# Sink attention on one Trainium2 core: the sink as a 129th score column, masks by complementary selects on GpSimd, a scale folded into the rotation tables, and a rotation moved

## The chip, the core and the metric

The kernel runs on one core of one Trainium2 chip. The core has five engines that work side by side and are ordered only by semaphores: TensorE (matmuls, called PE in the profile, with PEld for its weight loads), VectorE (DVE), ScalarE (ACT), GpSimd (POOL) and SyncE (SP), whose queue issues most transfers. TensorE writes to PSUM; VectorE and ScalarE read and write both memories; GpSimd works on SBUF alone. The metric is the time of one execution in device microseconds, as the median of several runs.

## The reference, cut to what matters

Two decoder layers work on 1024 positions of 1024 channels, float32. Layer 0 mixes tokens by pooling; after it one K/V with 4 heads of 64 is projected. Layer 1 projects queries (16 heads of 64), rotates them, and attends to that K/V in bands of 128 queries by 256 keys, with a learned sink for each head:

```python
def sliding_window_sink_attention(q, k, v, sinks):
    ...
    scores = jnp.einsum('bnqkgd,bnskd->bnkgqs', qb, kb).astype(jnp.float32) * (HEAD_DIM ** -0.5)
    diff = qpos - kpos
    valid = (diff >= 0) & (diff < WINDOW) & (kpos >= 0)     # WINDOW = 128
    scores = jnp.where(valid[None, :, None, None], scores, NEG_INF)
    ...
    probs = jax.nn.softmax(jnp.concatenate([scores, sink], axis=-1), axis=-1)[..., :-1]
    out = jnp.einsum('bnkgqs,bnskd->bnqkgd', probs.astype(v.dtype), vb)
    return out.reshape(b, s, N_HEADS * HEAD_DIM)
```

Around it stand RMS norms before and after each part, a SwiGLU of width 2816 and a gated per-layer embedding in each layer.

## The kernel before

Every large product is made of three matmuls: an operand is cut into a high part that TensorE takes at its fast float32 form and a rest ("hi" and "lo" in the names; cut_hi runs on ScalarE, cut_lo on VectorE). The program is one block of code for each engine, written out by hand; an engine runs its own list in order, and each wait stands in that list. So an instruction that waits holds up all that is behind it on its engine.

The stretch that the change touches lies between the K/V projection and layer 1's output projection. It has three parts.

**Query projection, 16 steps.** Step n makes 128 channels by 512 positions in PSUM bank 4 + n % 4. ScalarE copies it to SBUF (`q_copy`, tile q_raw, two buffers), the SyncE queue moves its 32-row groups past each other by four transfers (`q_swap`), and VectorE multiplies by the cosine table (`q_times_cos`) and, when the swapped copy is there, by the sine table and adds (`q_rotated`, two instructions, L1620 and L1622; counted in q_rot). The swapped copy goes to tmp, or for the steps from 12 on to H, a region that is free then. LAST_Q is step 15. From step 8 on the first scores and softmaxes are woven in.

**Attention, 32 steps** (STEPS_A; 8 query blocks by 4 K/V heads, 4 query heads each). For step n:

- TensorE: `turn_probs(n)` (four 128 x 128 transposes of the probabilities, L1756), `scores(n + 4)` (four heads by 256 keys, L1668, into one of two pairs of PSUM banks), `values(n - 1)` (L1806). scores(m) waits for the exponentials of m - 2 (at_probs), turn_probs(n) for the normed probabilities of n (at_normed) and both parts of n - 2, values(n) for both parts of n (at_pt_even, at_pt_odd).
- VectorE: a sum and a reciprocal for step n + 1 (L1727, L1733), for step n + 3 the merge of the two key blocks (`softmax_select`, L1687), its row maximum (L1693), the shift by the sink (L1700, L1703), and then `probs_before(n)` (L1778), which multiplies the turned probabilities by a mask. Since each query sees exactly 128 keys, of which key c lies in the earlier block where c > r and in its own block where c <= r, the merge puts them into one block of 128 columns; after the transpose the block is parted again into an earlier and an own part, for the two V blocks.
- ScalarE: `softmax_exp(n + 2)` (L1717 for the sink, four L1719 with their sums), `att_out(n - 2)` (L1816), `probs_copy(n)` (L1784, from PSUM to pt, two buffers: tmp and pt1; pt1 lies where q_raw lay).
- GpSimd: `softmax_norm(n + 1)` (L1745) and `probs_own(n)` (L1789, a select in place); behind step 16 o_first_hi and behind step 18 o_first_lo, which cut the first block of the output for its projection.

A step of each engine's list is one turn of its loop `for n in range(STEPS_A)`. In the list of VectorE the last rotation, q_rotated(LAST_Q), stands first, ahead of probs_before(0). In the last three steps VectorE also cuts blocks of the output weight w_o (o_cut_lo, L295).

**Output projection.** `o_pe_first` (blocks k = 0 and 1 ahead of turn_probs(31), the others behind values(31)) and then seven more tiles of positions.

## Time and profile before

| what | us |
|---|---|
| time of the runs: median of 3 (lowest, highest) | 1962.84 (1960.97, 1962.97) |
| the profiled execution: its own time | 1963.9 |
| its span, first to last instruction | 1962.2 |
| TensorE busy in the span | 1904.3 (97%) |
| VectorE busy | 1403.6 (72%) |
| ScalarE busy | 897.3 (46%) |
| GpSimd busy | 453.1 (23%) |
| mean granted clock of TensorE, as a share of full speed | 0.995 |

The busy times are sums over the whole span, and the stretch of attention has shares of its own. A matmul's end is modelled, so that starts are to be read rather than ends. Times in the rows below count from the first instruction of the span.

### The profile page before, as it was taken

Reading aid. Unit: us, or ns where it says so; the run is one execution under the profiler, and the core shown is the slowest. Engines: PE = TensorE matmul, PEld = TensorE weight load, DVE = VectorE, ACT = ScalarE, POOL = GpSimd, SP = SyncE. Lnnn points to the kernel's source line nnn. Section 1 sums busy time; section 2 is a strip of 40 time slices with the busy share of each in tenths; the row PEclk is TensorE's granted clock in tenths of the full one; section 3 lists DMA queues with packets and bytes.
Section 4 is the critical chain, followed back from the end, with each engine's and each line's share of the span. In section 5 each row is a group of like instructions: output and inputs, shape, how many; then the busy total and the mean of one; then the engine's idle time right before and its main releaser. Section 6 shows DMA issues by size and latency. Waiting matters only on the chain.

```text
span 1962.2 us, 28148 instructions
## 1 busy us (share of the span) xinstructions
PE 1904.3 (97%) x9006; PEld 1559.1 (79%) x9006; DVE 1403.6 (72%) x2198; ACT 897.3 (46%) x1766; POOL 453.1 (23%) x480
## 2 busy tenths in 40 slices
PE   7899999999999999999988999999999999999998
PEld 7778888888888878888855687888888888888787
DVE  4987777777777786564579658777777777777863
ACT  6744444444444454342267545444444444444631
POOL 2312222212222221010035211212222222222310
PEclk9999999999999999999989999999999999999999
DMA  5333322233333250354330213233333223235201
GB/s 201 108 97 100 94 91 86 76 105 91 103 92 91 88 200 29 132 209 134 88 111 2 70 38 123 73 105 91 103 91 92 86 76 102 91 107 179 95 31 67
DMA packets 228488, 193.75 MB, mean 99 GB/s; under 512 B 13248, under 2 KB 205120, under 8 KB 228416
## 3 DMA queue, kind: packets, MB, share of 16 engines
q1 hardware_dynamic: 224144, 188.63, 30.3%
q10 hardware_dynamic: 4272, 4.21, 0.7%
q8 instruction: 40, 0.66, 0.1%
q14 instruction: 32, 0.26, 0.0%
HBM read 163.43 MB, written 16.78 MB: 92 GB/s over the span
## 4 chain that ended last, share of the span: by engine, by line
PE 85%; DVE 9%; issue 2%; ACT 2%; DMA 1%; POOL 1%; SPq 0%; POOLq 0%; DVEq 0%; ACTq 0%
PE ps L833 14%; PE ps L835 14%; PE ps L834 14%; PE ps L319 7%; PE ps L321 7%; PE ps L320 7%; PE ps L932 7%; PE ps L930 7%; PE ps L931 7%; PE ps L395 1%; DVE small L1693 1%; PE ps L638 1%; DVE ps L1687 1%; DVE small L1700 1%; DVE w_ple_gate_lo L295 1%
## 5 line engine op out<-in xcount | busy, mean ns | idle before, releaser
L1255 DVE TENSOR_TENSOR H<-H,ps 128x512 f32<-128x512 f32 x496 | 328.0, 686 | 112.7 <-PE ps L932 111.0
L1117 POOL TENSOR_TENSOR s_raw<-s_raw,a_raw 128x512 f32<-128x512 f32 x66 | 87.5, 1328 | 766.2 <-DVE s_lo L1168 651.0
L833 PE MATMUL ps<-t_hi,s_hi 128*128 128x512 f32 x528 | 206.3, 391 | 7.2 <-DVE t_lo L1267 4.2
L834 PE MATMUL ps<-t_lo,s_hi 128*128 128x512 f32 x528 | 205.5, 389 | 0.0
L835 PE MATMUL ps<-t_hi,s_lo 128*128 128x512 f32 x528 | 205.4, 389 | 0.0
L1006 ACT ACTIVATE m<-ps 128x512 f32<-128x512 f32 x44 | 26.4, 600 | 263.8 <-PE ps L835 261.4
L833 PE MATMUL ps<-b_hi,a_hi 128*128 128x512 f32 x352 | 137.2, 390 | 0.0
L834 PE MATMUL ps<-b_lo,a_hi 128*128 128x512 f32 x352 | 137.1, 389 | 0.0
L835 PE MATMUL ps<-b_hi,a_lo 128*128 128x512 f32 x352 | 136.9, 389 | 0.0
L930 PE MATMUL ps<-wd_hi,d_ab_hi 128*128 128x512 f32 x336 | 130.7, 389 | 0.0
L931 PE MATMUL ps<-wd_lo,d_ab_hi 128*128 128x512 f32 x336 | 130.7, 389 | 0.0
L932 PE MATMUL ps<-wd_hi,d_ab_lo 128*128 128x512 f32 x336 | 130.7, 389 | 0.0
L833 PEld LDWEIGHTS ps<-t_hi,s_hi 128*128 128x128 f32 x528 | 99.1, 188 | 30.4 <-DVE t_lo L1267 5.8
L835 PEld LDWEIGHTS ps<-t_hi,s_lo 128*128 128x128 f32 x528 | 99.1, 188 | 20.7
L834 PEld LDWEIGHTS ps<-t_lo,s_hi 128*128 128x128 f32 x528 | 99.1, 188 | 20.3
L984 ACT ACTIVATE s_hi<-s_raw 128x512 fp32r<-128x512 f32 x132 | 82.8, 627 | 56.4 <-DVE s_raw L1117 56.4
L1168 POOL TENSOR_TENSOR a_lo<-a_raw,a_hi 128x512 fp32r<-128x512 f32 x60 | 80.9, 1349 | 114.4 <-ACT a_hi L984 114.4
L319 PE MATMUL ps<-w_ple_gate_hi,xt_hi 128*128 128x512 f32 x256 | 101.5, 397 | 1.5 <-DVE w_ple_gate_lo L295 0.8
L321 PE MATMUL ps<-w_ple_gate_hi,xt_lo 128*128 128x512 f32 x256 | 99.8, 390 | 0.0
L320 PE MATMUL ps<-w_ple_gate_lo,xt_hi 128*128 128x512 f32 x256 | 99.7, 389 | 0.0
L947 ACT ACTIVATE ps<-ps 128x512 f32<-128x512 f32 x88 | 51.2, 582 | 97.6 <-PE ps L932 90.8
L1161 DVE TENSOR_TENSOR wd_lo<-wd_raw,wd_hi 128x1024 fp32r<-128x1024 f32 x88 | 91.8, 1085 | 0.0
(298 smaller groups left out, 4936.4 us busy)
## 6 DMA issues: line engine op xcount, KB each, us to landing
a_raw<-in_w_ff_gate SPq DMA_DIRECT2D x88, 256.0 KB, 2.9
a_raw<-in_w_ff_up SPq DMA_DIRECT2D x88, 256.0 KB, 3.0
s_raw<-in_w_ff_up SPq DMA_DIRECT2D x88, 256.0 KB, 2.9
s_raw<-in_w_ff_gate SPq DMA_DIRECT2D x88, 256.0 KB, 3.0
wd_raw<-in_w_ff_down SPq DMA_DIRECT2D x44, 512.0 KB, 4.3
residual_spill<-H SPq DMA_DIRECT2D x24, 512.0 KB, 2.9
raw<-in_w_ple_gate SPq DMA_DIRECT2D x16, 512.0 KB, 5.0
back<-residual_spill SPq DMA_DIRECT2D x16, 512.0 KB, 5.2
```

The lines of the kernel that those rows point to most:

```text
L319: pe.matmul(out_, lhs[0], rhs[0], start=first, stop=False)
L320: pe.matmul(out_, lhs[0], rhs[1], start=False, stop=False)
L321: return pe.matmul(out_, lhs[1], rhs[0], start=False, stop=last)
L833: pe.matmul(ps[:, bank, :], w[0], x[0], start=fresh and k == 0, stop=False, skip_group_check=not fresh)
L834: pe.matmul(ps[:, bank, :], w[0], x[1], start=False, stop=False, skip_group_check=not fresh)
L835: last = pe.matmul(ps[:, bank, :], w[1], x[0], start=False, stop=k == 3, skip_group_check=not fresh)
L930: pe.matmul(ps[:, bank, :], a[0], wd_hi[:, b, :], start=fresh, stop=False, skip_group_check=not fresh)
L931: pe.matmul(ps[:, bank, :], a[0], wd_lo[:, b, :], start=False, stop=False, skip_group_check=not fresh)
L932: pe.matmul(ps[:, bank, :], a[1], wd_hi[:, b, :], start=False, stop=True, skip_group_check=not fresh).then_inc(F["down"], 1)
L1117: eng.tensor_tensor(form_raw(name), W_RAW[name][:, :, :], form_raw(other) if other != "A21" else W_RAW["A21"][:, :, :], op).then_inc(summe ...
L1161: dve.tensor_tensor(wd_lo[:, slots, :], wd_raw[:, slots, :], wd_hi[:, slots, :].bitcast(F32), ALU.subtract).then_inc(F["wd"], 1)
L1255: dve.tensor_tensor(dst, dst, src, ALU.add).then_inc(F["summed"], 1)
```

## The change

The scale 64 ** -0.5 is put into the query's rotation tables, so that scores come out scaled. The merge goes the other way: the own block is written into the earlier block where c <= r (for the first block of positions the earlier block is first filled with a large negative number where c > r, by one more instruction). That leaves the own block's columns free, and the sink is copied into the first of them, which lies behind the merged block as its 129th column. The row maximum, negated, is then taken over 129 columns, and the exponentials run over 129 columns, with the sums that they accumulate: the sum holds the sink's term. So two small instructions for the shift, one for the sink's exponential and one for its sum go, and one small copy comes. probs gets rows of 256 columns for each head.

VectorE's multiplication `probs_before` goes; GpSimd makes both parts of the turned probabilities from ScalarE's copy in `probs_part`: a select into the earlier part, a wait for it, and the select in place of before.

q_rotated(LAST_Q) moves in VectorE's list from the front of the attention loop to the end of its step 1, behind the softmax maximum of step 4. The copies of query steps 14 and 15 go to a free part of H and no longer to q_raw, so that pt1 is free after q_rotated(13).

```diff
-        "turned_cos": np.tile(np.cos(turned_angle), (4, 1)),
-        "turned_sin": np.tile(np.concatenate([-np.sin(turned_angle), np.sin(turned_angle)]), (2, 1)),
-        "mask_unit": np.concatenate([r > c, np.zeros((P, P)), r < c, np.full((P, P), NEG), np.zeros((P, D - 4 * P))], axis=1),
+        "turned_cos": np.tile(np.cos(turned_angle), (4, 1)) * HEAD ** -0.5,
+        "turned_sin": np.tile(np.concatenate([-np.sin(turned_angle), np.sin(turned_angle)]), (2, 1)) * HEAD ** -0.5,
+        "mask_unit": np.concatenate([r > c, r >= c, r < c, np.full((P, P), NEG), np.zeros((P, D - 4 * P))], axis=1),
...
+        def q_kept(n):
+            return q_raw[:, n % 2, :] if n < 14 else H[:, D + (n % 2) * HALF:D + (n % 2 + 1) * HALF]
...
-            act.activation(q_raw[:, n % 2, :], q_bank(n), ACT.Copy).then_inc(q_copied, 1)
+            act.activation(q_kept(n), q_bank(n), ACT.Copy).then_inc(q_copied, 1)
...
+        def with_sink(n):
+            return banks(2 * (n % 2)).rearrange("p (m c) -> p m c", c=2 * P)[:, :, 0:P + 1]
+
         def softmax_select(dve, n):
-            before, own = score_blocks(n)
+            merged, own = score_blocks(n)
             dve.wait_ge(at_scores, n + 1)
-            dve.copy_predicated(own, all_heads(take_before).bitcast(mybir.dt.uint32), before if n >= KV_HEADS else all_heads(nothing)
-                                ).then_inc(at_selected, 1)
+            if n < KV_HEADS:
+                dve.copy_predicated(merged, all_heads(above).bitcast(mybir.dt.uint32), all_heads(nothing)
+                                    ).then_inc(at_selected, 1)
+                dve.wait_ge(at_selected, 2 * n + 1)
+            dve.copy_predicated(merged, all_heads(take_own).bitcast(mybir.dt.uint32), own).then_inc(at_selected, 1)
+
+        def softmax_sink(dve, n):
+            g = n % 4
+            dve.wait_ge(at_selected, n + 1 + min(n + 1, KV_HEADS))
+            dve.tensor_copy(score_blocks(n)[1][:, :, 0:1], sinks_placed[:, GQA * g:GQA * (g + 1)].unsqueeze(2)
+                            ).then_inc(at_sink, 1)
 
         def softmax_row_max(dve, n):
-            dve.wait_ge(at_selected, n + 1)
-            dve.tensor_reduce(row_max[n % 2], score_blocks(n)[1], AX.X, ALU.max).then_inc(at_row_max, 1)
-
-        def softmax_shift(dve, n):
-            ...
-            dve.scalar_tensor_tensor(out=neg_max[par], in0=row_max[par], scalar=-HEAD ** -0.5, in1=neg_sinks[:, gs],
-                                     op0=ALU.mult, op1=ALU.min).then_inc(at_neg_max, 1)
-            dve.wait_ge(at_neg_max, n + 1)
-            dve.tensor_tensor(sink_gap[par], sinks_placed[:, gs], neg_max[par], ALU.add).then_inc(at_gap, 1)
+            dve.wait_ge(at_sink, n + 1)
+            dve.tensor_reduce(neg_max[n % 2], with_sink(n), AX.X, ALU.max, negate=True).then_inc(at_neg_max, 1)
...
         def softmax_exp(act, n):
-            act.wait_ge(at_gap, n + 1)
+            act.wait_ge(at_neg_max, n + 1)
             if n >= 4:
                 act.wait_ge(at_turned, n - 3)
-            act.activation(sink_exp[:, gs], sink_gap[par], ACT.Exp)
             for m in range(GQA):
-                last = act.activation(probs[g][:, m * P:(m + 1) * P], score_blocks(n)[1][:, m, :], ACT.Exp, scale=HEAD ** -0.5,
+                last = act.activation(probs[g][:, m * 2 * P:m * 2 * P + P + 1], with_sink(n)[:, m, :], ACT.Exp,
                                       bias=neg_max[par][:, m:m + 1], accum_out=sums[:, GQA * g + m:GQA * g + m + 1])
...
-        def softmax_sum(dve, n):
-            ...
-            dve.tensor_tensor(placed[:, gs], sums[:, gs], sink_exp[:, gs], ALU.add).then_inc(at_sum, 1)
...
+        def softmax_recip(dve, n):
+            dve.wait_ge(at_probs, n + 1)
+            dve.reciprocal(recip[:, gs], sums[:, gs]).then_inc(at_recip, 1)
...
         def pt_free(eng, n):
             elif n == 1:
-                eng.wait_ge(q_rot, done(LAST_Q))
+                eng.wait_ge(q_rot, done(13))
...
-        def probs_before(dve, n):
-            dve.wait_ge(at_copied, n + 1)
-            pt_free(dve, n)
-            dve.tensor_tensor(block_of(n, 0), turned_block(n), all_heads(from_before), ALU.mult).then_inc(at_pt_even, 1)
...
-        def probs_own(pool, n):
+        def probs_part(pool, n):
             pool.wait_ge(at_copied, n + 1)
+            pool.affine_select(block_of(n, 0), block_of(n, 1), pattern=[[0, GQA], [-1, P]], compare_op=ALU.is_ge, fill=0.0, base=-1,
+                               channel_multiplier=1).then_inc(at_pt_even, 1)
+            pool.wait_ge(at_pt_even, n + 1)
             pool.affine_select(block_of(n, 1), block_of(n, 1), pattern=[[0, GQA], [1, P]], compare_op=ALU.is_ge, fill=0.0, base=0,
                                channel_multiplier=-1).then_inc(at_pt_odd, 1)
...
             for n in range(STEPS_A):
-                if n == 0:
-                    q_rotated(dve, LAST_Q)
                 norm, score = 2 <= n < STEPS_A - 1, 0 < n < STEPS_A - 3
-                if norm:
-                    softmax_sum(dve, n + 1)
                 if score:
                     softmax_select(dve, n + 3)
                 if norm:
-                    softmax_reciprocal(dve, n + 1)
+                    softmax_recip(dve, n + 1)
                 if score:
+                    softmax_sink(dve, n + 3)
                     softmax_row_max(dve, n + 3)
-                    softmax_shift(dve, n + 3)
-                probs_before(dve, n)
+                if n == 1:
+                    q_rotated(dve, LAST_Q)
                 if n + 3 >= STEPS_A:
                     o_cut_lo(n + 3 - STEPS_A)
```

## Rows read from the trace of the kernel before

**Rows 1.** Waits of attention's steps, 1009 to 1086: who waited for whom; total, times, longest.

```profile
ACT sink_exp L1717 <- DVE small L1703: 17.7, 23, 2.4
...
PE ps L1668 <- ACT probs L1719: 8.9, 19, 1.7
```

**Rows 2.** Stretches by engine: length, busy times (instructions) of PE, PEld, DVE, ACT, POOL; PEclk, DMA.

```profile
1002.00:1005.00 3.00, 2.58 (x13) 1.63 (x14) 2.83 (x7) 2.25 (x12) 1.66 (x2) 0.50 1.02 416
...
1060.00:1086.00 26.00, 22.78 (x168) 13.81 (x168) 25.42 (x60) 19.96 (x93) 14.19 (x17) 1.00 0.00 1
...
1200.00:1201.00 1.00, 1.00 (x7) 1.00 (x6) 1.00 (x1) 0.94 (x2) 0.00 (x0) 0.50 1.09 337
```

**Rows 3.** DVE in order of time: start, length, line, operation, count [idle before <-releaser].

```profile
996.92 0.69 DVE L1620 TENSOR_TENSOR H<-H,turned_sin 128x512 f32<-128x512 f32 x1 [3.61 <-DMA H<-q_raw]
...
1025.57 0.68 DVE L1778 TENSOR_TENSOR pt<-ps,mask 128x512 f32<-128x512 f32 x1
1026.24 0.68 DVE L1687 COPY_PREDICATED ps<-mask,ps 128x512 f32<-128x512 uint32 x1
1026.84 0.16 DVE L1733 RECIPROCAL recip<-sums_placed 128x4 f32<-128x4 f32 x1
1026.96 0.69 DVE L1693 TENSOR_REDUCE small<-ps 128x4 f32<-128x512 f32 x1
1027.68 0.46 DVE L1700 SCALAR_TENSOR_TENSOR small<-small 128x4 f32<-128x4 f32 x1
1028.18 0.59 DVE L1703 TENSOR_TENSOR small<-sinks_placed,small 128x4 f32<-128x4 f32 x1
1028.69 0.68 DVE L1778 TENSOR_TENSOR tmp<-ps,mask 128x512 f32<-128x512 f32 x1
```

**Rows 4.** PE in order of time, as in rows 3; lengths are modelled.

```profile
999.00 1.98 PE L1806 MATMUL ps<-tmp,V 128*64 128x256 f32 x8 [3.90 <-DVE tmp L1778]
...
1009.86 0.66 PE L1756 MATMUL ps<-ident,probs 128*128 128x128 f32 x4
...
1017.85 0.66 PE L1756 MATMUL ps<-ident,probs 128*128 128x128 f32 x4
...
1019.51 1.08 PE L1806 MATMUL ps<-tmp,V 128*64 128x256 f32 x8
...
1060.54 1.13 PE L1668 MATMUL ps<-kT,qo 64*128 64x256 f32 x8 [1.67 <-ACT probs L1719]
...
1081.33 0.66 PE L1756 MATMUL ps<-ident,probs 128*128 128x128 f32 x4
...
1101.06 0.50 PE L319 MATMUL ps<-w_o_hi,o_first_hi 128*128 128x512 f32 x1 [1.14 <-DVE w_o_lo L295]
...
1198.66 1.35 PE L524 MATMUL ps<-ident,tmp 128*128 128x128 f32 x8 [2.16 <-DVE tmp L513]
```

**Rows 5.** ACT in order of time; one line may hold several.

```profile
992.95 2.00 ACT L291 ACTIVATE w_o_hi<-raw 128x1024 fp32r<-128x1024 f32 x2
...
1016.81 0.35 ACT L1719 ACTIVATE probs<-ps,small 128x128 f32<-128x128 f32 x1
...
1018.55 0.60 ACT L1784 ACTIVATE pt<-ps 128x512 f32<-128x512 f32 x1
```

**Rows 6.** POOL in order of time.

```profile
1027.09 1.04 POOL L1745 TENSOR_TENSOR probs<-probs,recip 128x512 f32<-128x512 f32 x1 [1.45 <-DVE recip L1733]
...
1028.12 0.64 POOL L1789 TENSOR_SCALAR_AFFINE_SELECT tmp<-tmp 128x512 f32<-128x512 f32 x1
...
1053.97 2.37 POOL L1847 TENSOR_TENSOR o_first_lo<-qo,o_first_hi 128x1024 fp32r<-128x1024 f32 x1
...
1092.45 1.62 POOL L1789 TENSOR_SCALAR_AFFINE_SELECT tmp<-tmp 128x512 f32<-128x512 f32 x1
```

**Rows 7.** Two more instructions of DVE, in order of time.

```profile
1054.54 1.81 DVE L1727 TENSOR_TENSOR sums_placed<-sums,sink_exp 128x4 f32<-128x4 f32 x1
...
1091.88 1.70 DVE L295 TENSOR_TENSOR w_o_lo<-raw,w_o_hi 128x1024 fp32r<-128x1024 f32 x1
```

More of the change, by code:

```diff
@@ L233, in trunk @@
         minus_half, eps = small[:, 12:13], small[:, 13:14]
-        row_max = [small[:, 16 + 4 * p:20 + 4 * p] for p in range(2)]
-        neg_sinks = small[:, 44:60]
         neg_max = [small[:, 24 + 4 * p:28 + 4 * p] for p in range(2)]
-        sink_gap = [small[:, 32 + 4 * p:36 + 4 * p] for p in range(2)]
         sums = Z["sums"]
-        sink_exp = Z["sink_exp"]
         sinks_placed = Z["sinks_placed"]
         recip = Z["recip"]
-        placed = Z["sums_placed"]
         ps = ctx.enter_context(nc.psum_tensor("ps", [P, 8, HALF], F32))
@@ L1606, in q_swap @@
             for c in range(4):
-                sp.dma_start(q_other(n)[32 * c:32 * c + 32, :], q_raw[32 * (c ^ 1):32 * (c ^ 1) + 32, n % 2, :]
+                sp.dma_start(q_other(n)[32 * c:32 * c + 32, :], q_kept(n)[32 * (c ^ 1):32 * (c ^ 1) + 32, :]
                              ).then_inc(q_swapped[n % 2], 16)
@@ L1652, in trunk @@
         mask = B["mask"]
-        neg_sinks_set = sem("neg_sinks_set")
-        at_scores, at_neg_max, at_gap = [sem(f"att_{x}") for x in ("scores", "neg_max", "sink_gap")]
-        at_probs, at_sum, at_recip, at_normed = [sem(f"att_{x}") for x in ("probs", "sum", "recip", "normed")]
+        sinks_set = sem("sinks_set")
+        at_scores, at_neg_max = [sem(f"att_{x}") for x in ("scores", "neg_max")]
+        at_probs, at_recip, at_normed = [sem(f"att_{x}") for x in ("probs", "recip", "normed")]
         at_turned, at_pv, at_out = [sem(f"att_{x}") for x in ("p_turned", "pv", "out")]
@@ L1670, in scores @@
             last.then_inc(at_scores, 1)
-        at_selected, at_row_max, at_copied = [sem(f"att_{x}") for x in ("selected", "row_max", "p_copied")]
-        from_before, take_before, nothing = [mask[:, k // 2, (k % 2) * P:(k % 2 + 1) * P] for k in (0, 2, 3)]
+        at_selected, at_sink, at_copied = [sem(f"att_{x}") for x in ("selected", "sink_placed", "p_copied")]
+        take_own, above, nothing = [mask[:, k // 2, (k % 2) * P:(k % 2 + 1) * P] for k in range(1, 4)]
         def all_heads(x):
@@ L1725, in softmax_sum @@
             gs = slice(GQA * (n % 4), GQA * (n % 4 + 1))
             dve.wait_ge(at_probs, n + 1)
-            dve.tensor_tensor(placed[:, gs], sums[:, gs], sink_exp[:, gs], ALU.add).then_inc(at_sum, 1)
-        def softmax_reciprocal(dve, n):
-            gs = slice(GQA * (n % 4), GQA * (n % 4 + 1))
-            dve.wait_ge(at_sum, n + 1)
-            dve.reciprocal(recip[:, gs], placed[:, gs]).then_inc(at_recip, 1)
-        def softmax_recip(dve, n):
-            softmax_sum(dve, n)
-            softmax_reciprocal(dve, n)
+            dve.reciprocal(recip[:, gs], sums[:, gs]).then_inc(at_recip, 1)
@@ L1742, in softmax_norm @@
             gs = slice(GQA * g, GQA * (g + 1))
-            by_head = probs[g][:, 0:GQA * P].rearrange("p (h k) -> p h k", h=GQA)
+            by_head = probs[g][:, :].rearrange("p (h k) -> p h k", h=GQA)[:, :, 0:P]
             pool.wait_ge(at_recip, n + 1)
@@ L1755, in turn_probs @@
             for m in range(GQA):
-                last = pe.transpose(ps[:, 4 + n % 2, m * P:(m + 1) * P], probs[n % 4][:, m * P:(m + 1) * P], ident[:, :])
+                last = pe.transpose(ps[:, 4 + n % 2, m * P:(m + 1) * P], probs[n % 4][:, m * 2 * P:m * 2 * P + P], ident[:, :])
             last.then_inc(at_turned, 1)
@@ L2096, in _ @@
                     softmax_norm(pool, n + 1)
-                probs_own(pool, n)
+                probs_part(pool, n)
                 if n == STEPS_A // 2:
@@ L2410, in first_maximum @@
                 in_place = sinks[:, :].rearrange("p (g b a) -> p g a b", b=2, a=2)
[L2411 to L2412 removed]
                 dve.tensor_copy(sinks_placed[:, :].rearrange("p (g a b) -> p g a b", a=2, b=2), in_place
[L2414 to L2415 removed]
+                                ).then_inc(sinks_set, 1)
+                dve.wait_ge(sinks_set, 1)
                 dve.wait_ge(hi_done, BASE["mask"] + 1)
```

10 lines of the change are left out of this document (1 added, 9 removed).

## The prediction

> **What bounds the kernel now.** I read the waits of the attention steps first, then stretches, then each engine's list in order of time. Nothing outside 992 to 1101 us is edited, so only that stretch can give or lose time; what comes after it waits for TensorE and moves along with the end of the stretch.
>
> In the waits, TensorE stands still for 8.9 us in 19 waits before scores, each time for ScalarE's exponentials, and ScalarE for 17.7 us in 23 waits for VectorE's last small instruction, the sink's gap L1703 [rows 1]. In the stretch from 1060 to 1086 VectorE is busy for 25.42 of 26.00 us, TensorE for 22.78, ScalarE for 19.96, GpSimd for 14.19, and the granted clock is 1.00 [rows 2]. So VectorE sets the pace: one of its steps, from one L1778 to the next, goes from 1025.57 to 1028.69, which is 3.12 us [rows 3]. TensorE's own pace is to be seen where it had a backlog and no wait: the transposes of steps 4 and 7 start at 1009.86 and 1017.85, three steps in 7.99, or 2.66 a step; of that transposes and scores take 1.66 (1017.85 to 1019.51) and values 1.00 [rows 4].
>
> Ahead of that lies a stall. TensorE stands still for 3.90 us before values(0), from 995.10 to 999.00 [rows 4]: on VectorE, probs_before(0) is queued behind the last rotation, which waits for its transfer until 996.92 [rows 3]. After the stall the clock is at 0.50 (the 1.2 GHz level): values(0) takes 1.98 where a later one takes 1.08 [rows 2, 4].
>
> **The change part by part.** *VectorE.* Gone from a step are probs_before (0.60 to 0.67 from start to start), the sum (within the same gap) and the shift L1700 and L1703 (1027.68 to 1028.69, 1.01). Left are the merge of the same shape (0.72 to the start of the maximum, 1026.24 to 1026.96, with the reciprocal of 0.16 inside it) and the maximum (0.72; the 129th column adds 4 elements to 512, below 0.01) [rows 3]. The new sink copy is not in the trace: four columns, so not less than the reciprocal's 0.16 for four columns and not more than a full 128x512 instruction's 0.69 [rows 3]; I take 0.20, nearest the reciprocal, and 0.03 for the wait behind it, the gap that L1700 keeps after the maximum (1027.65 to 1027.68). A step is 0.72 + 0.23 + 0.72 = 1.67, where it was 3.12. In the projection, four more merges (0.72 each, steps 0 to 3) stand where VectorE waits for transfers, as for the 3.61 us before 996.92 [rows 3]; without that cover they would cost 2.9.
>
> *ScalarE.* The sink's exponential goes. Four exponentials and the output copy last from 1016.81 to 1018.55, 1.74, and probs_copy 0.60 [rows 5]: 2.34 a step.
>
> *GpSimd.* Norm 1.04 and select 0.64 [rows 6]; the second select is another instruction of the same shape, so 0.64 again, and the wait between the two I put at 0.1 (0.03 by the gap on VectorE, 0.2 at most). A step becomes 1.04 + 0.64 + 0.1 + 0.64 = 2.42.
>
> So TensorE's 2.66 would set the pace, GpSimd next by 0.24, if the loops between engines close. The loop of scores over two steps is: scores 1.07, select 0.72, sink 0.23, maximum 0.72, exponentials 1.5 (the part of 1.74 ahead of the output copy, and its last sum), and some 0.3 for three hand-overs: 4.5, below 2 x 2.66 = 5.32. From the start of a transpose to both parts: 0.70 to the copy (1017.85 to 1018.55 [rows 4, 5]), its 0.60 and a hand-over of some 0.07 to the first select, 0.64 + 0.1 + 0.64, so 2.75; values(n) comes 2.66 + 1.66 = 4.32 after transpose n. Both close.
>
> *Steps 4 to 27.* Before, from 1009.86 to 1081.33: 71.47 [rows 4]. At 2.66 the 23 steps take 61.18: **10.3 gained**. Taken off is a stall by o_first: GpSimd's two extra instructions are 2.37 [rows 6] and, for o_first_hi of half the inputs, an estimate of 1.04 like the norm's, 3.41 in all. GpSimd makes up 0.24 in each of the two steps between, and norm(n + 2) is ready 1.5 ahead of its transpose (it starts when the selects of n end, 2.75 after transpose n, ends at 3.79, and is wanted at 5.32). That leaves 3.41 - 0.48 - 1.53 = **1.4 lost**, between 0 and 2.6. The upper end is for a reciprocal that waits out o_first_lo: the sum L1727 did so before, 1.81 long and ending with that instruction at 1056.3 [rows 6, 7].
>
> There the trace shows a lock between the two engines, and at 1092.45 a select took 1.62 in place of 0.64 while w_o was cut on VectorE in 1.70 [rows 6, 7]; L1700 and L1703, too, end when the norm (1028.13) and the select (1028.76) end [rows 3, 6]. The Trainium skill (SBUF — State Buffer, Who interferes with whom) says that VectorE shares a pair of SBUF ports with GpSimd under an exclusive lock, so that one waits for the other's whole instruction. The trace agrees, with the 1.81 above. The rule speaks against work moved to GpSimd, if the reciprocal needs that pair; by it the result would be that of rival A, else the sum here. In this sum the instructions that were held (L1700, L1703, L1727) are gone, and merge and maximum read PSUM and ran their 0.68 and 0.69 beside the norm.
>
> *The head, up to transpose 4.* The rotation of step 15 still waits until 996.92 and ends at 998.33 (0.72 + 0.69), but values(0) no longer waits for it: scores(5) end at 995.10, transpose 0 starts two times 1.66 before, at 991.8, and both parts are there 2.75 later, at 994.5; so values(0) starts at 995.1 and transpose 2 at 996.1. copy(1) follows ScalarE's w_o cut, which ends at 994.95 [rows 5], then come copy(1), 0.5, and the exponentials of 4, 1.5, to 996.95, scores(6) at 997.1. values(1) needs the bank of the last rotation: 998.4. On VectorE the merge of 5 and the reciprocal of 3 are now what is queued behind the rotation: 998.33 + 0.60 + 0.17 = 999.1, norm(3) to 1000.15, transpose 3 at 1000.2. The maximum of 5 is done at 1000.0, exponentials 5 at 1001.5, scores(7) at 1001.7, values(2) 1002.8, transpose 4 at 1003.8, before 1009.86: **6.1 gained**. The idle pieces are 0.4, 0.2, 0.7 and 0.8. Without any of them transpose 4 would come at 995.1 + 1.0 + 2 x 2.66 = 1001.4 (8.4 gained); if each hand-over costs 0.3 more than taken, 1.5 less (4.6). I take what the chain gives. The moved edit issues no transfer of its own: step 15's four swaps keep their place in SyncE's queue, and the reloads of H behind them wait for the same rotation at 998.3 as before. The other kept tiles and the folded scale add nothing: same instructions, and the first part of H is idle then.
>
> *The tail.* Before, from transpose 27 (1081.33) to the third block of o_pe_first (1101.06): 19.73 [rows 4]. Without scores, TensorE's step falls to 1.6, and GpSimd's 2.42 sets the pace of steps 28 to 31, with VectorE's w_o cuts (1.2 each) taking turns with the selects as at 1092.45 [rows 6, 7]: I make values(29) about 10.1 behind transpose 27, where it was 8.7. The two selects of step 31 stand in a row, 1.38, where one of 0.64 ran beside probs_before: 0.7 more. Of the 2.1 about half is given back, since both w_o blocks for TensorE are cut earlier (before, TensorE waited for one of them): **1.0 lost**, between a gain of 0.2 (no turns lost) and 3.5 (all of it, and a fall of the clock: the longest idle piece there may reach 1.6 to 2.8).
>
> Sum: 6.1 + 10.3 - 1.4 - 1.0 = 14.0. The profiled execution of before has 1963.9, its span 1962.2, and 1.7 lie around it; it is 1.1 above the median of 1962.84. So 1963.9 - 14.0 = 1949.9 as a profiled execution, 1948.8 as a median.
>
> **The rivals.** *A: VectorE held by GpSimd's lock.* If each reciprocal waits out a pair of selects, 1.3, the loop of scores grows to 5.8, or 2.9 a step: 23 x 0.24 = 5.5 less, and the o_first stall is 2.6, not 1.4: 14.0 - 6.7 = 7.3 gained, 1955.5. For it: the 1.81 [rows 7]. Against: the reciprocal has one source, falls when GpSimd has just ended its selects, and VectorE has 1.0 to spare in a step.
>
> *B: the clock falls again.* It was at 0.50 after idle times of 3.90 and 2.16, and stayed at 1.00 around one of 1.67 (1060.54) [rows 2, 4]. My head has pieces of 0.8 at most, my tail one of 1.6 to 2.8. A fall costs what half speed adds: 0.9 on each values (1.98 against 1.08), 2.5 on a step: one to two steps' worth, 2 to 5. Then 9 to 12 gained, 1951 to 1954.
>
> *C: slower, GpSimd becomes the bound.* If its selects took the 1.62 of 1092.45 each time [rows 6], a step would be 1.04 + 2 x 1.62 + 0.1 = 4.38: 23 x 4.38 = 100.7 against 71.47, 29.3 lost, with the head's 6.1 and the tail's 1.0 to 1987. It decides from a step of 3.3 on (71.47 + 6.1 - 1.0 over 23), that is from selects of 1.1. Against it: next to merges and maxima of VectorE every select of before ran in 0.64; only the w_o cut, which has two SBUF sources, stretched one.
>
> *D: no change.* GpSimd's step at about 3.1 (selects of 1.0), so that only the head is gained, less its tail: 0 to 3.9, about 1960.
>
> **How the numbers follow.** The forecast 0.69, A 0.12, B 0.12, C 0.04, D 0.03. The forecast alone reaches from 11 gained (head 4.6, stall 2.6, tail -1.0) to 17.8 (head 8.4, stall 0.9, tail 0): 1945 to 1952. A and B reach to 1955.5, and the range is 1945.0 to 1955.5, C and D outside. A difference of 0.2% is 3.9 us, about what a measurement of this kernel can tell from no change: faster 0.93, same 0.03, slower 0.04.
>
> **What would show it.** Transposes 2.66 apart between steps 5 and 16 with no wait before scores; VectorE with some 1.0 idle in each step, its waits now for scores; GpSimd busy about 2.3 of 2.66, selects at 0.64; no idle time above 1 us between 995 and 1004 and the clock at 1.00 there; one stall of about 1.4 at transpose 20, behind o_first_lo; transpose 4 at 1003.8, 27 near 1066, the third block of o_pe_first near 1087. Reciprocals above 0.2 would speak for A. The prediction is wrong if a TensorE step stays above 2.9, if selects stretch, or if the clock stays low past 1005.

## The result, and the profile after

The changed kernel takes 1947.71 us (median of 4 runs, 1947.13 to 1948.28) where the kernel before took 1962.54 (4 runs, 1960.97 to 1962.97): a ratio on record of 0.9926 (the medians alone give 0.9924), with a 95% interval of 0.9909 to 0.9943. The forecast was 1948.8 and faster. The profiled execution of after has 1947.13, its span 1945.4, 16.8 less than the span of before; the medians differ by 14.8. The 2.0 between the two come from the executions profiled: that of before lay 1.4 above its median, that of after 0.6 below.

The waits of the same kind of stretch as in [rows 1], here of the changed kernel from 1004 to 1066 (who waited for whom; total, times, longest):

```profile
DVE ps L1693 <- PE ps L1667: 25.0, 23, 2.1
...
PE ps L1746 <- POOL probs L1735: 0.9, 1, 0.9
```

The roles are exchanged. VectorE now waits 23 times, 25.0 us in all, for TensorE's scores; of TensorE's 8.9 us of waits for exponentials [rows 1] nothing is left, and its one wait on another engine is 0.9. VectorE in order of time (start, length, line, operation, idle before and its releaser) shows a step, then a reciprocal in the shadow of o_first_lo, then the three cuts of w_o at the end:

```profile
1037.05 0.69 DVE L1693 COPY_PREDICATED ps<-mask,ps 128x512 f32<-128x512 uint32 x1 [1.04 <-PE ps L1667]
1037.66 0.17 DVE L1727 RECIPROCAL recip<-sums 128x4 f32<-128x4 f32 x1
1037.78 0.17 DVE L1699 COPY ps<-sinks_placed 128x4 f32<-128x4 f32 x1
1037.98 0.69 DVE L1705 TENSOR_REDUCE small<-ps 128x4 f32<-128x516 f32 x1
1039.72 0.69 DVE L1693 COPY_PREDICATED ps<-mask,ps 128x512 f32<-128x512 uint32 x1 [1.04 <-PE ps L1667]
...
1045.66 0.17 DVE L1727 RECIPROCAL recip<-sums 128x4 f32<-128x4 f32 x1
...
1069.02 1.39 DVE L290 TENSOR_TENSOR w_o_lo<-raw,w_o_hi 128x1024 fp32r<-128x1024 f32 x1
...
1071.11 1.58 DVE L290 TENSOR_TENSOR w_o_lo<-raw,w_o_hi 128x1024 fp32r<-128x1024 f32 x1
...
1075.91 1.65 DVE L290 TENSOR_TENSOR w_o_lo<-raw,w_o_hi 128x1024 fp32r<-128x1024 f32 x1 [3.22 <-ACT w_o_hi L286]
```

A step, from merge to merge, is 2.67 (1037.05 to 1039.72) where it was 3.12 [rows 3], and 1.04 of it is idle. The sink copy takes 0.17, the maximum over 129 columns 0.69, as before over 128. GpSimd in order of time, around o_first_lo and in the tail:

```profile
1043.55 2.36 POOL L1834 TENSOR_TENSOR o_first_lo<-qo,o_first_hi 128x1024 fp32r<-128x1024 f32 x1
1045.87 1.04 POOL L1735 TENSOR_TENSOR probs<-probs,recip 128x512 f32<-128x512 f32 x1
1046.86 0.63 POOL L1773 TENSOR_SCALAR_AFFINE_SELECT pt<-pt 128x512 f32<-128x512 f32 x1
1047.57 0.64 POOL L1776 TENSOR_SCALAR_AFFINE_SELECT pt<-pt 128x512 f32<-128x512 f32 x1
1048.17 1.04 POOL L1735 TENSOR_TENSOR probs<-probs,recip 128x512 f32<-128x512 f32 x1
...
1069.66 1.26 POOL L1773 TENSOR_SCALAR_AFFINE_SELECT tmp<-tmp 128x512 f32<-128x512 f32 x1 [0.32 <-ACT tmp L1768]
...
1071.58 2.01 POOL L1735 TENSOR_TENSOR probs<-probs,recip 128x512 f32<-128x512 f32 x1
...
1076.55 1.50 POOL L1776 TENSOR_SCALAR_AFFINE_SELECT tmp<-tmp 128x512 f32<-128x512 f32 x1
```

Back to back its step is 2.30 (1045.87 to 1048.17), 0.37 under TensorE's 2.67, and both selects keep the 0.64 of [rows 6]; the wait between them adds 0.07 (1046.86 + 0.63 to 1047.57). Only beside the cuts of w_o are a norm and selects stretched, to 2.01, 1.26 and 1.50. TensorE, from transpose 0 to the third block of o_pe_first:

```profile
991.54 0.60 PE L1746 MATMUL ps<-ident,probs 128*128 128x128 f32 x4
...
996.74 1.13 PE L1667 MATMUL ps<-kT,qo 64*128 64x256 f32 x8 [0.29 <-ACT probs L1719]
998.13 1.08 PE L1793 MATMUL ps<-pt,V 128*64 128x256 f32 x8 [0.26 <-DVE qo L1621]
999.85 0.66 PE L1746 MATMUL ps<-ident,probs 128*128 128x128 f32 x4 [0.63 <-POOL probs L1735]
1001.21 1.14 PE L1667 MATMUL ps<-kT,qo 64*128 64x256 f32 x8 [0.70 <-ACT probs L1719]
1003.29 0.66 PE L1746 MATMUL ps<-ident,probs 128*128 128x128 f32 x4
...
1046.96 0.66 PE L1746 MATMUL ps<-ident,probs 128*128 128x128 f32 x4 [0.94 <-POOL probs L1735]
...
1065.62 0.55 PE L1746 MATMUL ps<-ident,probs 128*128 128x128 f32 x3
...
1074.99 1.08 PE L1793 MATMUL ps<-pt,V 128*64 128x256 f32 x8 [0.69 <-issue]
...
1078.86 0.60 PE L1746 MATMUL ps<-ident,probs 128*128 128x128 f32 x4
...
1081.61 1.08 PE L1793 MATMUL ps<-pt,V 128*64 128x256 f32 x8 [1.13 <-POOL pt L1773]
...
1085.50 0.50 PE L314 MATMUL ps<-w_o_hi,o_first_hi 128*128 128x512 f32 x1 [1.23 <-DVE w_o_lo L290]
```

In place of the 3.90 before values(0) [rows 4] stand four pieces of 0.26 to 0.70; transpose 4 starts at 1003.29, not 1009.86, transpose 27 at 1065.62, not 1081.33, the third block at 1085.50, not 1101.06. Between transposes 4 and 27 one stall is left, 0.94 at transpose 20, behind o_first_lo. By windows of the changed kernel (columns as in [rows 2]):

```profile
1002.00:1005.00 3.00, 3.00 (x26) 1.66 (x24) 1.59 (x4) 2.63 (x13) 2.68 (x5) 1.00 1.02 414
1040.00:1066.00 26.00, 25.06 (x191) 14.87 (x188) 15.28 (x40) 22.35 (x95) 24.16 (x31) 1.00 0.01 2
```

The clock, 0.50 in the first of these windows before [rows 2], is at 1.00 in both; over 26 us TensorE is busy for 25.06 and GpSimd, o_first_lo with it, for 24.16, where VectorE had been the full one.

Where the 16.8 of the two spans came from, by TensorE's starts before [rows 4] and after:

| stretch | before | after | gained | predicted |
|---|---|---|---|---|
| up to transpose 0 | 991.78 | 991.54 | 0.24 | 0 |
| transposes 0 to 4 (the head) | 18.08 | 11.75 | 6.33 | 6.1 |
| transposes 4 to 27 | 71.47 | 62.33 | 9.14 | 10.3 - 1.4 = 8.9 |
| transpose 27 to the third block (the tail) | 19.73 | 19.88 | -0.15 | -1.0 |
| from there to the end of the span | 861.14 | 859.90 | 1.24 | 0 |

The three middle rows give 15.3. The last row lies in code that the change leaves alone; the first holds the query projection, where it adds four merges that TensorE does not wait for. In a second profile of the changed kernel (after, run again, below) these two rows are 992.36 and 860.5, so they vary by 0.6 to 0.8 from one execution to the next, and little can be read from them.

### The profile page after: what moved, and what is told of

The parts are those of the page before. It is cut to its first block, busy times and chain, and to the rows that moved or that the text cites. A ratio compares the mean times of both kernels' runs of the same rounds, so it can differ in the third digit from the quotient of the medians.

```text
span 1945.4 us, 28023 instructions
## 1 busy us (share of the span) xinstructions
PE 1895.6 (97%) x9006; PEld 1552.9 (80%) x9006; DVE 1361.6 (70%) x2105; ACT 896.8 (46%) x1734; POOL 473.7 (24%) x512
## 4 chain that ended last, share of the span: by engine, by line
PE 89%; DVE 5%; issue 2%; POOL 1%; ACT 1%; DMA 1%; SPq 0%; POOLq 0%; DVEq 0%; ACTq 0%
PE ps L828 14%; PE ps L830 14%; PE ps L829 14%; PE ps L314 7%; PE ps L316 7%; PE ps L315 7%; PE ps L927 7%; PE ps L925 7%; PE ps L926 7%; PE ps L1667 1%; PE ps L1793 1%; PE ps L390 1%; PE ps L633 1%; PE ps L1746 1%; DVE t_lo L1262 1%
```

## The experiments

The theory: TensorE's 2.67 sets the new step; either half of the edit, the sink column or the selects, takes VectorE below it, and the head needs the moved rotation, the free pt1 and the short softmax together. Its rivals: VectorE held by GpSimd's lock (one engine's instruction waits for the other's), and the rotation alone as the source of the gain. All kernels, with TensorE's starts as in the table above (the last column: transpose 0 to the first product of the next tile of the output projection):

| kernel | median (range), us | ratio to before on the same chip [95%] | head | transposes 4 to 27 | transpose 0 to next tile |
|---|---|---|---|---|---|
| before (profile above) | 1962.54 (1960.97 to 1962.97) | | 18.08 | 71.47 | 116.25 |
| after (profile above) | 1947.71 (1947.13 to 1948.28) | 0.9926 [0.9909, 0.9943] | 11.75 | 62.33 | 100.90 |
| after, run again | 1949.04 (1948.41 to 1950.19) | 0.9928 [0.9914, 0.9941] | 11.63 | 62.33 | 100.76 |
| multiplication on VectorE | 1947.17 (1946.60 to 1948.39) | 0.9919 [0.9903, 0.9936] | 12.34 | 61.37 | 98.42 |
| shift kept | 1951.94 (1951.64 to 1954.36) | 0.9946 [0.9929, 0.9962] | 14.43 | 63.75 | 105.24 |
| rotation moved only | 1960.59 (1959.53 to 1962.09) | 0.9986 [0.9977, 0.9996] | 13.61 | 73.66 | 113.94 |
| rotation first | 1953.27 (1952.37 to 1955.49) | 0.9952 [0.9936, 0.9969] | 17.02 | 62.34 | 106.17 |
| copies in q_raw | 1952.12 (1951.60 to 1953.75) | 0.9943 [0.9927, 0.9958] | 16.27 | 62.34 | 106.30 |
| third select | 1963.13 (1961.80 to 1968.45) | 1.0004 [0.9994, 1.0013] | 11.66 | 72.08 | 114.78 |
| multiplication from step 4 | 1945.35 (1944.46 to 1949.62) | 0.9911 [0.9898, 0.9925] | 11.64 | 61.37 | 97.74 |
| early cuts | 1943.43 (1942.67 to 1944.24) | 0.9898 [0.9883, 0.9914] | 11.85 | 61.82 | 95.82 |
| rotation after step 2 | 1944.49 (1942.99 to 1948.73) | 0.9913 [0.9899, 0.9927] | 11.18 | 61.37 | 96.47 |

**Multiplication on VectorE.** The changed kernel, with the earlier part made by VectorE's multiplication again.

```diff
         def probs_part(pool, n):
             pool.wait_ge(at_copied, n + 1)
-            pool.affine_select(block_of(n, 0), ..., base=-1, channel_multiplier=1).then_inc(at_pt_even, 1)
-            pool.wait_ge(at_pt_even, n + 1)
...
                 if n == 1:
                     q_rotated(dve, LAST_Q)
+                probs_before(dve, n)
```

> The changed kernel, but VectorE makes the earlier part again by its multiplication, and GpSimd has one select a step, as before; sink column, folded scale and moved rotation stay. Theory (the slowest engine alone sets the step): VectorE's step is 1.55 + 0.60 = 2.15 us, GpSimd's 1.70, both under TensorE's 2.67, so transposes 4 to 27 still come 2.67 apart, the stall behind o_first_lo (0.94 in the changed kernel) is gone, the head loses some 0.6 (the multiplication of step 1 stands behind the rotation), the tail gains up to 1: 1946 to 1948, no slower than the changed kernel. Rival (each piece of work taken off VectorE gives its share): 0.60 of the 1.45 us is put back, so 0.41 of the step's gain of 0.46 goes, 2.85 a step, some 4.4 slower: 1952.

1947.17: no slower than the full change. Steps 4 to 27 take 61.37, each of the 23 between 2.66 and 2.71. VectorE's step with the multiplication fits; it even waits for ScalarE's copy:

```profile
1037.92 0.69 DVE L1768 TENSOR_TENSOR tmp<-ps,mask 128x512 f32<-128x512 f32 x1 [0.44 <-ACT tmp L1774]
```

Since GpSimd has one select less, the stall at transpose 20 is gone (0.96 less). From transpose 27 to the third block it is 17.74 where the full change has 19.88. Its head is slower, 12.34. So the selects for both parts aren't needed for the pace; outside the head they cost.

**Shift kept.** The other half: the softmax of before, with its shift and sum, both selects on GpSimd, the rotation moved.

```diff
-        def probs_before(dve, n):
-            ...
         def probs_own(pool, n):
             pool.wait_ge(at_copied, n + 1)
+            pool.affine_select(block_of(n, 0), ..., base=-1, channel_multiplier=1).then_inc(at_pt_even, 1)
+            pool.wait_ge(at_pt_even, n + 1)
...
-                if n == 0:
-                    q_rotated(dve, LAST_Q)
...
                     softmax_shift(dve, n + 3)
-                probs_before(dve, n)
+                if n == 1:
+                    q_rotated(dve, LAST_Q)
```

> The kernel before with the two selects on GpSimd and the moved rotation, but with the shift and the sum of before (three small two-source instructions on VectorE a step) and no sink column. By busy time alone VectorE's step is 3.12 - 0.60 = 2.52 us or less, under TensorE's 2.67: then the result is that of the changed kernel, 1947 to 1949. Theory (lock): L1700, L1703 and the sum each wait out the GpSimd instruction that is running, and GpSimd is now busy for 2.3 us of a step in place of 1.7: each waits 0.3 to 0.6, and the step is 2.9 to 3.3, so that the head's 6 are gained and little else: 1953 to 1960.

The steps of 2.9 and more that the lock was to bring did not come: a steady step is 2.67, with VectorE idle for 0.44 of it. VectorE of this kernel in a steady step, and beside o_first_lo:

```profile
1027.87 0.50 DVE L1704 SCALAR_TENSOR_TENSOR small<-small 128x4 f32<-128x4 f32 x1
1028.40 0.16 DVE L1707 TENSOR_TENSOR small<-sinks_placed,small 128x4 f32<-128x4 f32 x1
...
1047.10 1.75 DVE L1704 SCALAR_TENSOR_TENSOR small<-small 128x4 f32<-128x4 f32 x1
1048.88 0.96 DVE L1707 TENSOR_TENSOR small<-sinks_placed,small 128x4 f32<-128x4 f32 x1
```

and GpSimd of the same kernel at those times:

```profile
1027.31 1.04 POOL L1749 TENSOR_TENSOR probs<-probs,recip 128x512 f32<-128x512 f32 x1
1028.67 0.63 POOL L1787 TENSOR_SCALAR_AFFINE_SELECT tmp<-tmp 128x512 f32<-128x512 f32 x1 [0.32 <-ACT tmp L1782]
...
1046.46 2.37 POOL L1848 TENSOR_TENSOR o_first_lo<-qo,o_first_hi 128x1024 fp32r<-128x1024 f32 x1
1048.77 1.05 POOL L1749 TENSOR_TENSOR probs<-probs,recip 128x512 f32<-128x512 f32 x1
```

The lock is real: L1704 ends with the norm (1028.37 and 1028.35), and beside o_first_lo it takes 1.75 and ends with that instruction, L1707 behind it 0.96. But in a steady step the second small instruction falls into GpSimd's 0.32 of waiting for the next copy and takes 0.16, so one hold of some 0.3 (0.50 against 0.16) is all that is paid. Around o_first the steps are 3.24, 3.33 and 3.82, 2.4 more than three of 2.67. So each half of the change reaches TensorE's pace alone, and their gains don't add.

The time, 1951.94, lies between the two expectations. Its head of 14.43 holds something that neither named, a fall of the clock (PE, and a window with the columns of [rows 2]):

```profile
1002.32 1.79 PE L1672 MATMUL ps<-kT,qo 64*128 64x256 f32 x8 [1.67 <-ACT probs L1723]
...
1000.00:1005.00 5.00, 3.33 (x18) 2.07 (x20) 3.50 (x11) 3.84 (x20) 3.47 (x5) 0.77 1.02 405
```

Behind an idle piece of 1.67 the granted clock is at 0.50 from 1003 to 1006. From these scores to the next values it takes 1.72 in place of 1.07, and from there to transpose 4 1.90 in place of 1.01. So 1.5 of the 14.43 are the clock's, and without them the head would be some 12.9 (an estimate from these starts). In the next kernel the same piece of 1.67 left the clock at 1.00.

**Rotation moved only.** Before, with the rotation's new place, the copies in H and the earlier free pt1.

```diff
+        def q_kept(n):
+            return q_raw[:, n % 2, :] if n < 14 else H[:, D + (n % 2) * HALF:D + (n % 2 + 1) * HALF]
...
-                eng.wait_ge(q_rot, done(LAST_Q))
+                eng.wait_ge(q_rot, done(13))
...
-                if n == 0:
-                    q_rotated(dve, LAST_Q)
...
                     softmax_shift(dve, n + 3)
+                if n == 1:
+                    q_rotated(dve, LAST_Q)
                 probs_before(dve, n)
```

> The kernel before with nothing but the last rotation moved behind the maximum of step 4 (and the copies of steps 14 and 15 in H). Theory: the head's gain is the moved rotation's: TensorE's one idle time of 3.9 us becomes pieces of 1 or less, the granted clock stays at 1.00, transpose 4 comes 5 to 6 us earlier; the steps stay at 3.12: 1956 to 1958. Rival: the head's gain needs the parts on GpSimd as well, since the multiplications of steps 1 and 2 now queue behind the rotation; then an idle time over 2 us stays, the clock falls, and it is 1960 to 1963.

1960.59, less gain than expected, and not for the rival's reason: the clock is at 1.00 through 1015 and the longest idle piece of the head is 1.67. The head is 4.5 shorter (13.61), but steps 4 to 27 are 2.2 longer (73.66): before, TensorE came out of its stall with exponentials made ahead and ran its first steps at 2.66; now VectorE's 3.12 shows from the first step on. Where VectorE sets the pace, about half of the earlier start on TensorE is given back.

**Rotation first.** The changed kernel, with the rotation at the front of VectorE's loop again.

```diff
+                if n == 0:
+                    q_rotated(dve, LAST_Q)
...
-                if n == 1:
-                    q_rotated(dve, LAST_Q)
```

> The changed kernel with the last rotation at the front of the attention loop again. Theory: the maximum of step 4 waits behind the rotation (998.0), its exponentials end at 1001, TensorE stands idle for 4 to 5 us ahead of scores(6), the granted clock falls to 0.50 for some 10 us, transpose 4 comes 6 to 9 us later: 1953 to 1957. Rival: since GpSimd now makes both parts, values(0) no longer waits for VectorE, the idle time falls into pieces without the move, and the result stays within 2 us of the changed kernel's 1947.7.

**Copies in q_raw.** The changed kernel, with the last copies in q_raw again, so that pt1 is free only after the last rotation.

```diff
-            return q_raw[:, n % 2, :] if n < 14 else H[:, D + (n % 2) * HALF:D + (n % 2 + 1) * HALF]
+            return q_raw[:, n % 2, :]
...
-                eng.wait_ge(q_rot, done(13))
+                eng.wait_ge(q_rot, done(LAST_Q))
```

> The changed kernel with the copies of query steps 14 and 15 in q_raw again, so that pt1 is free only after the last rotation. Theory: ScalarE's copy of step 1 waits for the rotation (998.0), and the exponentials of step 4 are queued behind it: scores(6) come at 1000.2 in place of 996.7, one idle time of TensorE of 3.5 to 4 us stands there, the granted clock falls, and the head takes 15 to 17 in place of 11.7: 1952 to 1956. Rival: the copy of step 1 is needed only for values(1), which waits for the rotation anyway, so the move of the rotation alone carries the head's gain: within 1 us of the changed kernel.

Both lose the head, 17.02 and 16.27, and keep the steps, 4 to 27 at 62.34; both times are in the expected ranges. With the rotation first, TensorE stands still for 4.93 before scores(6), since the merge of step 4 on VectorE is behind the rotation:

```profile
1001.43 2.08 PE L1667 MATMUL ps<-kT,qo 64*128 64x256 f32 x8 [4.93 <-ACT probs L1719]
```

With the copies in q_raw the same exponentials are late by another way: on ScalarE they stand behind probs_copy(1), which waits for the rotation:

```profile
998.78 0.60 ACT L1768 ACTIVATE pt<-ps 128x512 f32<-128x512 f32 x1 [3.34 <-DVE qo L1621]
```

The window from 1000 to 1005 shows what follows the 4.93 (rotation first):

```profile
1000.00:1005.00 5.00, 3.57 (x16) 2.04 (x16) 2.66 (x8) 3.44 (x18) 2.92 (x4) 0.50 1.01 402
```

The clock is at 0.50 (the 1.2 GHz level), and scores that take 1.13 take 2.08. So of the moved rotation and the free buffer neither does without the other: with one of them alone the head stays 4.5 to 5.3 longer.

Copies in q_raw loses 0.88 in the tail as well (20.76 for 19.88). There the clock was at 0.50 from 1079 to 1082, and values(29) took 1.97 for 1.08:

```profile
1080.24 1.97 PE L1793 MATMUL ps<-pt,V 128*64 128x256 f32 x8 [0.23 <-issue]
```

The idle pieces ahead of it, 1.17 and 0.84, are those of the changed kernel (1.17 and 0.85), where the clock stayed at 1.00.

**Third select.** The changed kernel, with the own part's select made twice.

```diff
+            pool.affine_select(block_of(n, 1), block_of(n, 1), ..., base=0, channel_multiplier=-1).then_inc(at_third, 1)
+            pool.wait_ge(at_third, n + 1)
             pool.affine_select(block_of(n, 1), block_of(n, 1), ..., base=0, channel_multiplier=-1).then_inc(at_pt_odd, 1)
```

> The changed kernel with one select more a step on GpSimd (the own part's select done twice, which changes nothing in it). Theory (GpSimd is next behind TensorE): its step becomes 2.30 + 0.70 = 3.00, above TensorE's 2.67: transposes 4 to 27 come 3.0 apart, 7.7 more, the stall behind the o_first cuts grows by 1 to 3, the tail by 1 to 2: 1956 to 1961. Rival (GpSimd is off the path, TensorE or VectorE sets the step whatever GpSimd does): within 2 us of the changed kernel.

GpSimd of this kernel, one step:

```profile
1019.62 1.04 POOL L1735 TENSOR_TENSOR probs<-probs,recip 128x512 f32<-128x512 f32 x1
1020.61 0.64 POOL L1773 TENSOR_SCALAR_AFFINE_SELECT pt<-pt 128x512 f32<-128x512 f32 x1
1021.32 0.64 POOL L1776 TENSOR_SCALAR_AFFINE_SELECT pt<-pt 128x512 f32<-128x512 f32 x1
1022.03 0.64 POOL L1779 TENSOR_SCALAR_AFFINE_SELECT pt<-pt 128x512 f32<-128x512 f32 x1
1022.63 1.04 POOL L1735 TENSOR_TENSOR probs<-probs,recip 128x512 f32<-128x512 f32 x1
```

The step is 3.01, with no idle time on GpSimd, and TensorE's steps are 3.00 to 3.01: one select more makes GpSimd the bound. 1963.13 is above what was expected: 14.1 more than the full change on the same chip. 9.75 of it lie in steps 4 to 27 (5.27 and 3.94 for the two steps around o_first, which no slack absorbs any longer), 4.2 in the tail, where 1 to 2 were expected (transpose 27 at 1075.19, third block at 1099.29: 24.10 against 19.88).

**After, run again.** The changed kernel unchanged, beside the two that follow and the third select on one chip.

> The changed kernel itself, beside the others on one chip: 1947 to 1949. The two gaps of about 2.2 to 2.7 us at the heads of the two FFNs (near 78 and 1181), which no edit touches, fell to a clock of 0.50 in some profiles and not in others; each fall is worth 0.7 to 1.0 us of the total and is no part of any comparison here.

1949.04, with a head of 11.63 and steps of 62.33: the stretches of the table repeat within 0.14, the median within 1.3.

**Multiplication from step 4.** GpSimd makes both parts in steps 0 to 3, from step 4 on VectorE multiplies.

```diff
         def probs_part(pool, n):
             pool.wait_ge(at_copied, n + 1)
+            if n < 4:
+                pool.affine_select(block_of(n, 0), ..., base=-1, channel_multiplier=1).then_inc(at_pt_even, 1)
+                pool.wait_ge(at_pt_even, n + 1)
...
+                if n >= 4:
+                    if n == 4:
+                        dve.wait_ge(at_pt_odd, n)
+                    probs_before(dve, n)
```

> The changed kernel with VectorE's multiplication from step 4 on, and both selects on GpSimd only in steps 0 to 3. Theory (which engine makes the parts matters only where that engine is late): the head is the changed kernel's (transposes 0 to 4 in 11.75), steps 4 to 27 take 61.4 as with the multiplication throughout (no stall behind o_first_lo), transpose 27 to the third block of o_pe_first 17.7 in place of 19.9: 3 us below the changed kernel in the stretch, 1944 to 1946. Rival (the selects on GpSimd are what frees VectorE): steps of 2.8 and more from step 4 on, slower than the changed kernel.

It has the head of the full change (11.64, 0.70 better than with the multiplication throughout), the steps of the multiplication (61.37) and its tail (17.77): 3.0 less than the full change from transpose 0 to the next tile (97.74 against 100.76), 3.7 in the medians, though the ranges overlap.

**Early cuts.** That kernel, with w_o's cuts for o_pe_first moved to where VectorE and ScalarE have time.

```diff
                 if n == 1:
+                    o_cut_lo(0)
                     q_rotated(dve, LAST_Q)
...
-                if n + 3 >= STEPS_A:
-                    o_cut_lo(n + 3 - STEPS_A)
+                if n == 10:
+                    o_cut_lo(1)
+                if n >= STEPS_A - 2:
+                    o_cut_lo(EARLY + n - (STEPS_A - 2))
```

(ScalarE's o_cut_hi likewise: two in the last two steps, the rest ahead of the last two att_out.)

> The kernel with the multiplication from step 4 on, and the w_o cuts earlier: VectorE cuts block 0 ahead of the last rotation and block 1 in step 10, ScalarE cuts blocks 2 and 3 in steps 30 and 31 and the others ahead of the last two output copies. Theory: the tail's waits of TensorE for w_o (0.58 and 1.11 with the multiplication throughout) go, for at most 0.5 in step 10: 1 to 1.7 us less than with the cuts late, 1942.5 to 1945. Rival: the cut in front of the rotation takes turns with GpSimd's selects of step 1 and delays values(1) and the maximum of 5, and the gain is given back in the head.

1943.43, all runs below all of the full change on that chip. No wait for w_o is left in the tail, which takes 15.35 for 17.77; TensorE's longest idle piece there is 0.42. The cut in step 10 costs one step of 3.11. What the rival named is there too, but small: the cut ahead of the rotation took 1.54 and the head is 0.21 longer. This is the lowest ratio found, 0.9898 of before, though its interval overlaps those of the two kernels beside it.

**Rotation after step 2.** The multiplication from step 4, the rotation one step later still, and VectorE's cuts in steps 28 to 31 (ScalarE's as in early cuts).

```diff
-                if n == 1:
+                if n == 2:
                     q_rotated(dve, LAST_Q)
...
-                if n + 3 >= STEPS_A:
-                    o_cut_lo(n + 3 - STEPS_A)
+                if n + 4 >= STEPS_A:
+                    o_cut_lo(n + 4 - STEPS_A)
```

> The kernel with the multiplication from step 4 on, the last rotation one step later still (behind the maximum of step 5 and the reciprocal of 3), VectorE's w_o cuts of blocks 0 to 3 in steps 28 to 31 and ScalarE's of the rest ahead of the last two output copies. Theory: VectorE works off step 5's softmax while it would wait for the transfer (1.7 us), so the idle times of 0.63 and 0.71 ahead of transpose 3 and scores(7) go: head 10.3 to 10.7 in place of 11.64, steps 61.4, no wait for w_o in the tail: 1 to 1.5 below the kernel with early cuts, 1941.5 to 1943.5. Rival: the softmax of step 5 outlasts the transfer, the rotation and with it values(1) come later by what is saved, and the head stays at 11.6.

1944.49 is above what was expected. The head is 0.46 shorter, not 1.0 or more: TensorE now waits 1.15 before values(1) for the rotation, whose first multiplication was stretched:

```profile
997.37 1.54 DVE L1619 TENSOR_TENSOR H<-H,turned_sin 128x512 f32<-128x512 f32 x1
```

It has two sources in SBUF, took 0.69 one step earlier (990.20), and here stands beside a norm (997.32, 1.04) and a select that took 1.09 on GpSimd. It reads as the lock; it wasn't tried without them. The tail, 17.13, has no wait for w_o, but is 1.8 longer than with early cuts: selects beside the cuts took 1.62 twice, and TensorE stood idle for 1.14 and 0.96 ahead of transpose 30 and values(29).

## Why the prediction was right

**What bounds the kernel, and TensorE's floor.** VectorE's step was the bound and TensorE's 2.66 the next: shown by the steady 2.67 of the changed kernel, of the sink column without the selects (multiplication on VectorE) and of the selects without the sink column (shift kept), by the 3.12 that stays when neither is there (rotation moved only), and by VectorE's 25.0 us of waits for scores.

**VectorE's and GpSimd's steps.** VectorE was put at 1.67 and has 2.67 - 1.04 = 1.63; the sink copy at 0.20, measured 0.17. GpSimd was put at 2.42 and has 2.30: its instructions overlap by a few hundredths, and the wait cost 0.07, not 0.1.

**The head.** The chain forecast scores(6), values(1), transpose 3, scores(7) and transpose 4 at 997.1, 998.4, 1000.2, 1001.7 and 1003.8; they came at 996.74, 998.13, 999.85, 1001.21 and 1003.29, with idle pieces of 0.29, 0.26, 0.63, 0.70 for 0.4, 0.2, 0.7, 0.8. Of the 0.5 at the end, 0.24 was there at transpose 0. That the parts are all needed the runs showed: the head is 17.02 without the moved rotation, 16.27 without the free pt1, 14.43 with the shift kept (1.5 of it the clock's), 12.34 with the multiplication on VectorE, and 13.61 with the rotation moved and neither half of the rest.

**The stall by o_first** was 0.94, not 1.4. GpSimd's step, 0.12 shorter than in the sum, gives 0.24 of the difference over the two steps between; the other 0.2 the runs don't split. That it is GpSimd's extra work the multiplication on VectorE shows, where it is gone.

**The tail** was mis-sized: -0.15 for -1.0. Both losses came, the first at less than half of its size. values(29) starts 9.37 behind transpose 27, where 8.71 was before and 10.1 forecast, with norm and selects stretched beside the cuts; the two selects in a row cost 0.71 at values(31) (an idle piece of 1.13 for 0.42), as forecast. And 1.2 was given back, where the forecast had 1.1: from values(29) to transpose 31 it takes 3.87 instead of 5.08, 1.21 less, since TensorE's wait of 0.78 for a cut of w_o in between, and some 0.4 of short gaps around it, are gone. 0.66 - 1.21 + 0.71 - 0.01 is the 0.15. So of the 0.85 by which this term was off, 0.7 is the delay of values(29), put at 1.4 and measured at 0.66. TensorE of the kernel before at these places:

```profile
1090.04 1.08 PE L1806 MATMUL ps<-pt,V 128*64 128x256 f32 x8 [0.49 <-DVE pt L1778]
...
1093.63 0.50 PE L319 MATMUL ps<-w_o_hi,o_first_hi 128*128 128x512 f32 x1 [0.78 <-DVE w_o_lo L295]
...
1095.12 0.60 PE L1756 MATMUL ps<-ident,probs 128*128 128x128 f32 x4
...
1097.16 1.08 PE L1806 MATMUL ps<-pt,V 128*64 128x256 f32 x8 [0.42 <-DVE pt L1778]
```

**Rival A (the lock).** Refuted for the reciprocal: at 1045.66 one ran in 0.17 inside o_first_lo's 2.36, the sink copy after it began inside it and took 0.17 too, and none of the 30 reciprocals from 985 to 1100 took more than 0.18. The Trainium skill (SBUF — State Buffer, Who interferes with whom) limits the lock, on VectorE's side, to two-port modes and instructions with two sources in SBUF. The traces agree: L1704 and L1707 of the kernel with the shift (1.75, 0.96), which have two sources, were held, and w_o's cuts (up to 1.65, where the five behind 1084 take 1.22); reciprocals were not.

**Rival B (the clock).** It stayed at 1.00 through the whole stretch of after, over idle pieces up to 1.23. That is in part luck: it fell behind a piece of 1.67 in the head of shift kept, so that the piece of 1.67 around which the prediction saw it stay was no safe guide, and behind 1.17 and 0.84 in the tail of copies in q_raw, pieces that the changed kernel has too. The two falls cost 1.5 and 0.9, where the prediction had 2 to 5 for one.

**Rival C (GpSimd the bound)** needed selects of 1.1; they were 0.64. The third select shows how near it was, though: the gain is already gone at a GpSimd step of 3.01, not at the 3.3 worked out, because that sum set no stall by o_first beside the steps and held the tail's loss at 1.0 (it was 4.4, 24.10 against 19.73).

**The sum.** 14.0 forecast, 15.3 in the touched stretches of the profiled executions (0.2 more in the head, 0.2 in the steps, 0.85 in the tail), 14.8 in the medians.

## What to carry to other kernels

Price an edit by what the next slowest engine leaves: of two edits that each take the bound engine below it, one is enough for the steady pace, and there the other is only cost (here the stall by o_first and the tail, 3 us, against 0.7 that the selects gain in the head). A move in one engine's queue pays in full only if every other holder of the same wait moves too, a buffer's release in another engine's queue among them, and if the engine that it relieves does not set the steady pace behind it. An engine that was idle for nearly half of the time can stand next to the bound after one such edit: work out its new step, and the single large instructions in its queue, before giving it more.

## What the runs showed of the hardware that was not expected

**The clock after like idle times.** In code that the change leaves alone, at the start of layer 1's gated unit, TensorE has an idle time of 2.15 to 2.16 in every one of these kernels. In the profile of before the clock was at 0.50 behind it [rows 2, 4]; in the changed kernel it was not:

```profile
1183.07 1.09 PE L519 MATMUL ps<-ident,tmp 128*128 128x128 f32 x8 [2.16 <-DVE tmp L508]
```

```profile
1184.00:1185.00 1.00, 1.00 (x11) 1.00 (x10) 1.00 (x1) 0.80 (x2) 0.00 (x0) 1.00 1.00 303
```

Of the twelve profiles the clock fell there in five (before, multiplication on VectorE and from step 4, early cuts, rotation after step 2) and stayed at 1.00 in seven. In attention it is the same: behind 1.67 it fell in shift kept and stayed at 1.00 in before (1060.54) and in rotation moved only; it stayed at 1.00 around pieces of 2.18, 2.22 and 2.32 in third select; and it fell behind 1.17 and 0.84 in copies in q_raw, but not in after. So the length of the idle time alone doesn't decide it, and what does these runs don't show.

Nor do they show what a fall costs in the gated unit. From the eight transposes there to a later start of TensorE, the one behind an idle piece of 0.72, it took 12.73 to 13.10 in the five profiles with the fall (13.10 in before) and 12.27 to 12.98 in the seven without (12.27 in after, 12.84 in its repeat). The ranges overlap, so the 0.7 to 1.0 that the expectation of the repeat named isn't borne out, and the 1.24 of the last row of the table stays open.
